# First loads of a hybrid encoder trunk: halves of the RMSNorm shared by two engines, norm weights turned alone, two more warm-up products

### What is the reference?

```python
def rmsnorm(x, g):
    y = x * lax.rsqrt(jnp.mean(x * x, axis=-1, keepdims=True) + EPS)
    return y * g

h = jnp.concatenate([meta, x], axis=1)                       # (16 + 256) x 2048
u = rmsnorm(h, attn_norm)
glu_a, glu_b, qkv, z, beta_logit, decay_logit = split_in_proj(u @ w_in)
y_conv = conformer_conv(glu_a, glu_b, ...)
y_delta = gated_deltanet(qkv, z, beta_logit, decay_logit, ...)
h = h + jnp.concatenate([y_conv, y_delta], axis=-1) @ w_out
u = rmsnorm(h, ffn_norm)
h = h + hier_moe(u, ...)                                     # 32 experts, weights of 12 MB each, float32
out = rmsnorm(h, final_norm)[:, 16:]
```

### What was edited?

- ScalarE, not VectorE, squares meta. Of each tile of x, ScalarE squares and sums the first 1024 columns, VectorE the last 1024; VectorE's sum, divided by D and with EPS added, goes into ScalarE's logarithm as its bias. Then VectorE scales the first half by rstd and ScalarE the second.
- Only attn_norm (16 rows) is turned ahead of meta; the other small vectors (rows 16 to 56) are turned and copied with the convolution weights, at the fourth tile of the projection. TensorE's first turn waits for 2 loads and no longer for 7.
- VectorE's order: meta's copy into uT comes after groups 0 and 1; then groups 4, 2, 6. Meta is turned into bank 1, the groups go through banks 2 to 6.
- One warm-up product of 512 columns is added at the start (6 become 7), one of 256 columns between the two tiles' turns.

```diff
--- before.py
+++ after.py
@@ -165,7 +165,7 @@
 def loads_through(b):
     return sum(2 if BLOCKS[i][0] == "ba" else 1 for i in range(b % 3, b + 1, 3))
 
-N_FIRST, N_ROWS, N_LATER = 7, 3, 10
+N_FIRST, N_ROWS, N_LATER = 2, 8, 10
 
 
 
@@ -197,10 +197,14 @@
 
 SQUARES_AFTER = 7
 
-WARM = 6
-
-
-UT_BY_DVE, UT_BY_ACT = (0, 1, 2, 4, 6), (3, 5, 7)
+WARM = 7
+
+
+UT_BY_DVE, UT_BY_ACT = (0, 1, "meta", 4, 2, 6), (3, 5, 7)
+
+
+def at_dve(i):
+    return UT_BY_DVE.index(i)
 
 GATHER_FIRST = (5, 6, 4, 7)
 
@@ -314,6 +318,8 @@
         coef_s, coef_a, coef_b, coef_o = (small[:, 248 + 4 * i:252 + 4 * i] for i in range(4))
         oo, ro, rq2, lnt = (small[:, 264 + 4 * i:268 + 4 * i] for i in range(4))
         lnq = small[:, 280:284]
+        half_ssq = small[:, 280:282]
+        half_bias = small[:, 282:284]
 
         logit = small[:, 0:72].rearrange("p (t n) -> p t n", t=TT)
         g8 = small[:, 72:88].rearrange("p (t n) -> p t n", t=TT)
@@ -368,6 +374,8 @@
         logit_part = sem("logit_part")
         x_normed = sem("x_normed")
         x_squared = sem("x_squared")
+        m_normed = sem("m_normed")
+        x_half_normed = sem("x_half_normed")
         warm_zeroed = sem("warm_zeroed")
         x_turned = sem("x_turned")
         ut_dve = sem("ut_dve")
@@ -668,28 +676,39 @@
                 mm(banks[7], region_h[:, 0:P], region_h[:, P:P + BANK], start=True, stop=True)
 
             pe.wait_ge(first_loaded, 16 * N_FIRST)
-            tr(banks[7][:, 0:57], rows[0:57, 0:P], ident[0:57, 0:57]).then_inc(cols_turned, 1)
-
-            pe.wait_ge(x_normed, 1)
+            tr(banks[7][:, 0:16], rows[0:16, 0:P], ident[0:16, 0:16]).then_inc(cols_turned, 1)
+
+            def warm(n):
+
+                for _ in range(n):
+                    mm(banks[0][:, 0:256], region_h[:, 0:P], region_h[:, P:P + 256], start=True, stop=True)
+
+            pe.wait_ge(m_normed, 1)
             for k in range(KD):
-                last = tr(banks[6][:, META * k:META * (k + 1)], m_in[:, P * k:P * (k + 1)], ident[0:META, 0:META])
+                last = tr(banks[1][:, META * k:META * (k + 1)], m_in[:, P * k:P * (k + 1)], ident[0:META, 0:META])
             last.then_inc(x_turned, 1)
 
             for i in range(2 * 4):
 
                 t, g = i // 4, i % 4
-                pe.wait_ge(x_normed, 2 + 2 * t + g // 2)
+                if i == 4:
+                    warm(1)
+                if g < 2:
+                    pe.wait_ge(x_normed, 1 + t)
+                else:
+                    pe.wait_ge(x_half_normed, 1 + t)
                 if i >= 5:
 
-                    pe.wait_ge(ut_dve, 2 + UT_BY_DVE.index(i - 5))
+                    pe.wait_ge(ut_dve, 1 + at_dve(i - 5))
                 for k in range(4):
-                    last = tr(bk[1 + i % 5][:, k, :], x_in[:, t, P * (4 * g + k):P * (4 * g + k + 1)], ident)
+                    last = tr(bk[2 + i % 5][:, k, :], x_in[:, t, P * (4 * g + k):P * (4 * g + k + 1)], ident)
                 last.then_inc(x_turned, 1)
 
             def turn_rows():
 
 
                 pe.wait_ge(rows_loaded, 16 * N_ROWS)
+                tr(banks[7][:, 0:57], rows[0:57, 0:P], ident[0:57, 0:57])
                 for i, (n, at) in enumerate(((96, 57), (124, 153), (124, 277))):
                     last = tr(banks[7][:, at:at + n], rows[0:n, P * (i + 1):P * (i + 2)], ident[0:n, 0:n])
                 last.then_inc(cols_turned, 1)
@@ -732,7 +751,7 @@
 
                         for i in (g, 4 + g):
                             if i in UT_BY_DVE:
-                                pe.wait_ge(ut_dve, 2 + UT_BY_DVE.index(i))
+                                pe.wait_ge(ut_dve, max(1 + at_dve(i), 1 + at_dve("meta")))
                             else:
                                 pe.wait_ge(ut_act, 1 + UT_BY_ACT.index(i))
 
@@ -1223,23 +1242,27 @@
                 own.settle()
                 act_fn(rstd[0:m, i:i + 1], lnt[0:m, i:i + 1], ACT.Exp, scale=-0.5).then_inc(rstd_ready, 1)
 
-            rows_of = ((attn_norm, 0), (ffn_norm, 16), (delta_norm_g, 32), (conv_dw_b, 33), (conv_ln_g, 41), (conv_ln_b, 49))
-            loads = [(m_in, meta, meta_loaded), (ident, cst_in[:, 0:P], first_loaded)]
-            loads += [(rows[r:r + a.shape[1] // P, 0:P], a[0].rearrange("(r n) -> r n", n=P), first_loaded) for a, r in rows_of]
-            assert len(loads) == 1 + N_FIRST
-            for dst, src, loaded in loads:
-                act.dma_start(dst, src).then_inc(loaded, 16)
-
-            act.wait_ge(x_squared, 1)
+            rows_of = ((ffn_norm, 16), (delta_norm_g, 32), (conv_dw_b, 33), (conv_ln_g, 41), (conv_ln_b, 49))
+            act.dma_start(m_in, meta).then_inc(meta_loaded, 16)
+            act.dma_start(ident, cst_in[:, 0:P]).then_inc(first_loaded, 16)
+            act.dma_start(rows[0:16, 0:P], attn_norm[0].rearrange("(r n) -> r n", n=P)).then_inc(first_loaded, 16)
+            for a, r in rows_of:
+                act.dma_start(rows[r:r + a.shape[1] // P, 0:P], a[0].rearrange("(r n) -> r n", n=P)).then_inc(rows_loaded, 16)
+
+            act.wait_ge(meta_loaded, 16)
+            own.then(act_fn(region_h[0:META, D:], m_in, ACT.Square, accum_out=ssq[0:META, 0:1]))
+            own.settle()
             rstd_of(0, META)
-            act.wait_ge(x_loaded0, 16)
-            own.then(act_fn(junk, x_in[:, 0, :], ACT.Square, accum_out=ssq[:, 1:2]))
-            own.settle()
-            rstd_of(1, P)
-            act.wait_ge(x_loaded1, 16)
-            own.then(act_fn(region_h[:, D:], x_in[:, 1, :], ACT.Square, accum_out=ssq[:, 2:3]))
-            own.settle()
-            rstd_of(2, P)
+            for t, loaded in enumerate((x_loaded0, x_loaded1)):
+                act.wait_ge(loaded, 16)
+                own.then(act_fn(region_h[:, D:D + D // 2], x_in[:, t, 0:D // 2], ACT.Square, accum_out=ssq[:, t + 1:t + 2]))
+                own.settle()
+                act.wait_ge(x_squared, t + 1)
+                own.then(act_fn(lnt[:, t + 1:t + 2], ssq[:, t + 1:t + 2], ACT.Ln, bias=half_bias[:, t:t + 1], scale=1.0 / D))
+                own.settle()
+                act_fn(rstd[:, t + 1:t + 2], lnt[:, t + 1:t + 2], ACT.Exp, scale=-0.5).then_inc(rstd_ready, 1)
+                act.wait_ge(rstd_ready, 2 + t)
+                act_fn(x_in[:, t, D // 2:], x_in[:, t, D // 2:], ACT.Copy, scale=rstd[:, t + 1:t + 2]).then_inc(x_half_normed, 1)
 
             act.wait_ge(cols_ready, 1)
             for i in UT_BY_ACT:
@@ -1247,7 +1270,7 @@
                 t, g = i // 4, i % 4
                 act.wait_ge(x_turned, 2 + i)
                 for k in range(4):
-                    last = act_fn(uT[:, 4 * g + k, META + P * t:META + P * (t + 1)], bk[1 + i % 5][:, k, :], ACT.Copy,
+                    last = act_fn(uT[:, 4 * g + k, META + P * t:META + P * (t + 1)], bk[2 + i % 5][:, k, :], ACT.Copy,
                                   scale=g_attn[:, 4 * g + k:4 * g + k + 1])
                 last.then_inc(ut_act, 1)
 
@@ -1519,42 +1542,48 @@
                 own.then(ins)
                 own.settle()
 
-            dve.wait_ge(meta_loaded, 16)
-            stt(out=region_h[0:META, D:], in0=m_in, scalar=1.0, in1=m_in, op0=ALU.mult, op1=ALU.mult,
-                accum_out=ssq[0:META, 0:1]).then_inc(x_squared, 1)
-            dve.wait_ge(cols_turned, 1)
-            dve.tensor_copy(cols[:, 0:57], banks[7][:, 0:57]).then_inc(cols_ready, 1)
-            dve.wait_ge(rstd_ready, 1)
-            ts(m_in, m_in, rstd[0:META, 0:1], None, ALU.mult).then_inc(x_normed, 1)
-
-            def normalise(t):
+            def square_half(t):
+
+                dve.wait_ge((x_loaded0, x_loaded1)[t], 16)
+                v = x_in[:, t, D // 2:]
+                step(stt(out=region_h[:, D // 2:D], in0=v, scalar=1.0, in1=v, op0=ALU.mult, op1=ALU.mult,
+                         accum_out=half_ssq[:, t:t + 1]))
+                ts(half_bias[:, t:t + 1], half_ssq[:, t:t + 1], 1.0 / D, EPS, ALU.mult, ALU.add).then_inc(x_squared, 1)
+
+            def normalise_half(t):
 
                 dve.wait_ge(rstd_ready, 2 + t)
-                for half in range(2):
-                    v = x_in[:, t, D // 2 * half:D // 2 * (half + 1)]
-                    ts(v, v, rstd[:, t + 1:t + 2], None, ALU.mult).then_inc(x_normed, 1)
+                v = x_in[:, t, 0:D // 2]
+                ts(v, v, rstd[:, t + 1:t + 2], None, ALU.mult).then_inc(x_normed, 1)
 
             def take_x(i):
 
                 t, g = i // 4, i % 4
                 dve.wait_ge(x_turned, 2 + i)
-                tt(uT[:, 4 * g:4 * g + 4, META + P * t:META + P * (t + 1)], bk[1 + i % 5], b4(g_attn[:, 4 * g:4 * g + 4]), ALU.mult
+                tt(uT[:, 4 * g:4 * g + 4, META + P * t:META + P * (t + 1)], bk[2 + i % 5], b4(g_attn[:, 4 * g:4 * g + 4]), ALU.mult
                    ).then_inc(ut_dve, 1)
 
-            normalise(0)
+            square_half(0)
+            dve.wait_ge(rstd_ready, 1)
+            ts(m_in, m_in, rstd[0:META, 0:1], None, ALU.mult).then_inc(m_normed, 1)
+            normalise_half(0)
```

(14 more changed lines are left out.)

### What did one profiled run look like?

The page is one execution under the profiler, slowest core; times in us unless marked ns, Lnnn a source line. Parts: engine busy times, 40 slices in busy tenths (PEclk is TensorE's granted clock), DMA queues, the critical chain, the costliest instruction groups (busy, mean ns, idle before and its releaser), DMA issues.

```text
span 1560.9 us, 19575 instructions
## 1 busy us (share of the span) xinstructions
PE 1530.8 (98%) x8086; PEld 841.1 (54%) x8086; DVE 523.7 (34%) x1110; ACT 229.5 (15%) x481; POOL 55.6 (4%) x58
## 2 busy tenths in 40 slices
PE   8999999999999999999999999999999999999997
PEld 6888777777876445444344344434434434434432
DVE  2466347743484114131221321321321321321323
ACT  2002313222222203010100100000000000000003
POOL 0000021002020000000000000000000000000000
PEclk9999999999999999999999999999999999999999
DMA  9653331141236036899999999999999999999996
GB/s 349 198 176 129 108 109 55 55 154 63 109 109 244 26 134 278 355 402 423 409 428 429 429 430 427 428 430 429 428 428 429 430 429 427 428 429 429 430 427 263
DMA packets 71160, 479.54 MB, mean 307 GB/s; under 512 B 11681, under 2 KB 20402, under 8 KB 42674
## 3 DMA queue, kind: packets, MB, share of 16 engines
q1 hardware_dynamic: 70816, 478.55, 74.9%
q10 hardware_dynamic: 290, 0.23, 0.1%
HBM read 476.66 MB, written 2.10 MB: 307 GB/s over the span
## 4 chain that ended last, share of the span: by engine, by line
PE 79%; DMA 15%; DVE 3%; ACT 1%; issue 1%; SPq 0%; ACTq 0%; POOL 0%; DVEq 0%
PE bank L1070 24%; PE bank L741 20%; DMA ring<-in_w_up_dram 12%; PE bank L1095 9%; PE bank L889 7%; PE bank L1150 5%; PE bank L1032 5%; DMA ring<-in_w_down_dram 2%; PE bank L1088 1%; PE bank L827 1%; PE bank L810 1%; DVE region_m L1698 1%; PE bank L830 1%; DMA rows<-in_conv_ln_b_dram 0%; PE bank L686 0%
## 5 line engine op out<-in xcount | busy, mean ns | idle before, releaser
L1070 PE MATMUL bank<-ring,region_m 128*64 128x512 f32 x2048 | 453.1, 595 | 3.9 <-DMA ring<-in_w_up_dram 3.8
L741 PE MATMUL bank<-region_u,ring 128*128 128x272 f32 (+2 forms) x1536 | 371.2, 395 | 0.0
L741 PEld LDWEIGHTS bank<-region_u,ring 128*128 128x128 f32 x1536 | 284.9, 191 | 52.8 <-issue 0.9
L1070 PEld LDWEIGHTS bank<-ring,region_m 128*64 128x64 f32 x2048 | 142.2, 137 | 276.9 <-issue 268.4
L1095 PE MATMUL bank<-region_qy,region_s 128*64 128x512 f32 x992 | 218.4, 592 | 0.5 <-issue 0.5
L1095 PEld LDWEIGHTS bank<-region_qy,region_s 128*64 128x64 f32 x992 | 71.6, 137 | 140.7 <-issue 137.8
L1932 DVE TENSOR_TENSOR region_s<-region_s,bank 64x512 f32<-64x512 f32 x32 | 22.1, 692 | 356.5 <-ACT region_s L1436 356.5
L1032 PEld LDWEIGHTS bank<-region_m,region_u 128*128 128x128 f32 x960 | 108.4, 192 | 12.2 <-issue 12.2
L1150 PE MATMUL bank<-region_m 128*128 128x512 f32 x256 | 114.1, 599 | 0.0
L1032 PE MATMUL bank<-region_m,region_u 128*128 128x128 f32 x960 | 111.2, 277 | 0.0
L1698 DVE SCALAR_TENSOR_TENSOR region_m<-region_qy,cols,region_m 128x256 f32<-128x256 f32 x240 | 108.7, 517 | 2.1 <-DVE region_qy L1726 1.0
(11 more groups left out here) (264 smaller groups left out, 827.4 us busy)
## 6 DMA issues: line engine op xcount, KB each, us to landing
region_qy<-in_w_down_dram SPq DMA_DIRECT2D x62, 2048.0 KB, 19.7
ring<-in_w_gate_dram SPq DMA_DIRECT2D x59, 2048.0 KB, 17.2
ring<-in_w_up_dram SPq DMA_DIRECT2D x59, 2048.0 KB, 21.6
ring<-in_w_in_dram SPq DMA_DIRECT2D x40, 1024.0 KB, 7.1
ring<-in_w_out_dram SPq DMA_DIRECT2D x12, 1024.0 KB, 5.4
ring<-in_w_gate_dram SPq DMA_DIRECT2D x9, 1024.0 KB, 7.6
ring<-in_w_up_dram SPq DMA_DIRECT2D x9, 1024.0 KB, 10.2
ring<-in_w_in_dram SPq DMA_DIRECT2D x16, 512.0 KB, 4.9
```

The lines of the kernel that those rows point to most:

```text
L741: last = mm(banks[n % 2][:, 0:width], slot[s][:, 512 * k + P * j:512 * k + P * (j + 1)], uT[:, 4 * g + k, T - width:T], start=g == k == 0, ...
L1070: last = mm(banks[x_][CAP * v:CAP * (v + 1), :], uTe[:, 4 * g + k, CAP * x_:CAP * (x_ + 1)], w_gu[v][:, k0:k0 + 512], start=g == k == 0, s ...
```

### How long did it take before?

| | |
|---|---|
| median of 3 runs | 1562.84 us |
| profiled execution: time, span | 1562.8 us, 1560.9 us |
| PE (TensorE matmul) busy | 1530.8 us, 98% |
| DVE (VectorE) busy | 523.7 us, 34% |
| ACT (ScalarE) busy | 229.5 us, 15% |
| granted TensorE clock, mean | 0.995 of full |
| chain that ended last | PE 79%, DMA 15%, DVE 3%, ACT 1%, issue 1% |
| DMA | 479.54 MB, mean 307 GB/s; 428 to 430 GB/s in most slices from the 18th on |

### What was expected?

TensorE's own work bounds the projection's start: warm-ups to 10.07 us, then 0.3, 1.84, 6.14 and 0.43 give about 18.8, 2.1 us earlier. Less 0.1, net gain 2.0 us: 1560.8 us, range 1559.5 to 1562.2.

### What happened to the run time?

About level: a run takes 0.23% less time than it did.

| | before | after |
|---|---|---|
| median of 7 runs | 1562.84 us (1561.89 to 1563.61) | 1558.57 us (1557.46 to 1561.24) |
| ratio to before | | 0.9977, 95% interval 0.9967 to 0.9987 |
| profiled execution: time, span | 1562.8 us, 1560.9 us | 1558.89 us, 1557.1 us |
| granted TensorE clock, mean | 0.995 | 0.997 |
| PE, DVE, ACT busy | 1530.8, 523.7, 229.5 us | 1528.8, 522.8, 232.3 us |

The ratio of 0.9977 is 3.6 us, and its interval goes from 2.0 to 5.2 us. In two later batches the kernel before took 1562.12 us (33 executions) and 1562.49 us (15), so 4.27 is rather the upper part of what the change brings.

The account below looks back on a forecast made before the run.

Parts of the forecast that it names:

- what is bound: Whole kernel: TensorE runs almost without a gap from 20.94 us, so an earlier projection start passes to the end nearly whole.
- the turn of the other vectors: Inside the projection: the small vectors' turn, moved there from ahead of meta, costs 0.1 us.
- the early part: Ahead of meta's turns: first turn needs two early loads; warm-ups end at 10.07 us, then small turn with hand-over, 0.3.
- the warm-ups: Start of the kernel, TensorE: they ended at 9.21 us; one more costs 0.86 and ends at 10.07.
- the load of the norm weights: Ahead of TensorE's first turn: one of the two loads it needs, said only to be issued early.
- the term of the turns: Ahead of the projection, TensorE: meta 1.84 us, x 6.14 and the product in the middle 0.43.
- the sentence that closed off this way: Ahead of the turns: idle stretches before the old turns did not slow them, and the new ones are shorter.
- a risk on the slow side: At the turns: TensorE's clock falls to 1.2 GHz, turns double, 8.0 us more, time 1568.8; slower by over 0.2%: 0.04.
- TensorE's own work decides: Ahead of the projection: both halves are scaled by about 11 us, a microsecond before TensorE can ask for them.
- those copies: VectorE's copies during the turns just keep up: group 2 is read near 17.9 us, when the last group's turn wants its bank.

### Why was the prediction wrong?

**The main cause of the 4.27 us.** The input projection, behind which everything runs in order, starts 4.56 us earlier (16.38 us, 20.94 before), for two reasons. The larger is TensorE's clock: with the shorter idle stretch ahead of them, the turns of meta and x run at the granted clock 1.00 (2.4 GHz), where the old ones ran at 0.50 (1.2 GHz) until the last microsecond. This is shown by itself: the kernel before with nothing but three more products of zeros, which keep TensorE busy until shortly before the turns, kept the clock at 1.00, started its projection at 18.78 us, 2.16 earlier, and took 1560.49 us. Its interval (0.9982 to 1.0) just reaches no gain, but its trace leaves no doubt on the rate: 16 turns of x in 1.98 us, where the kernel before needs 6.14 for 32. And the kernel after with one product of zeros at the start instead of seven lost 3.45 us of the start and nearly all of the gain: meta and the first tile turned at half rate, projection at 19.83 us, 1561.29 us. The other reason is the schedule: meta's turns begin at 10.26 us instead of 12.96, since the first turn waits for two early loads and VectorE no longer copies columns ahead of scaling meta. The two help each other, so their shares depend on which is counted first: the clock is worth 2.16 us of the start in the old schedule and 3.45 in the new one (0.26 us of which is a first turn that began later, 10.43 us and not 10.17, as its load landed later), the schedule 1.11 us at the low clock and 2.40 at the full one.

**Right: what is bound.** The forecast said that an earlier start of the projection passes to the end nearly whole. The lead was 4.56 us at its start, 4.21 when the experts' products begin and 4.27 in the medians (3.8 between the two profiled spans). One small term was off: the turn of the other vectors, which comes back inside the projection, was forecast at 0.1 us and costs 0.35.

**Right, but for its pieces: the early part.** Meta's turns were forecast to begin near 10.4 us and began at 10.26. The pieces were off by little and in both directions: the warm-ups ended at 9.55 us and not 10.07, and then the load of the norm weights, of which the forecast had only said that it is issued early, landed at 10.13 and held the first turn. That it mattered is shown by waiting for all seven loads again: the first turn came at 11.38 us, and the kernel took 1560.65 us.

**Wrong: the term of the turns.** The forecast took 1.84 us for meta and 6.14 for x from the trace of the kernel before and carried them over, 8.41 us with the added product. From meta's first turn to the projection the kernel after takes 6.12 us. The 2.3 us between them are nearly the whole miss (18.8 forecast, 16.38 measured). The numbers were read rightly, but they were durations at the 1.2 GHz level (all but the last microsecond), and the change removed the reason for that level. The sign was in the trace of the kernel before already: in the stretch 13 to 19 us the granted clock is 0.50, and a record of a turn lasts 421 ns there.

**Wrong: the sentence that closed off this way.** The forecast said that the idle stretches before the old turns did not slow them, and took this as a reason that the clock would not fall in the new kernel either. They did slow them: TensorE was idle for 3.5 of the 3.75 us from 9.21 to 12.96, and at 13 us the granted clock was 0.50. So the clock was held to be a risk on the slow side, when it was a gain on the fast side. The price put on that risk, 8.0 us for turns that double, was wrong with it: the durations that were to double held the low level already. The share of 9 tenths that the overview shows for the clock averages a slice of 39 us; some seven slow microseconds at the start don't show in it.

**Wrong in consequence: TensorE's own work decides.** The forecast had TensorE's own products set the start of the projection. With turns at full rate VectorE is the limit: the last group's turn waits 0.69 us for VectorE's copy of group 2, and the chain runs through VectorE from 10.44 to 15.62 us. The forecast saw those copies end at 17.9 us, just in time for slow turns; the fast turns handed the limit to them. It is here that sharing squares and scaling between ScalarE and VectorE counts, by 0.68 us of the start: with whole tiles on ScalarE again the projection started at 17.06 us, and the kernel took 1559.6 us.

**What stays open.** Whether the two added products bring anything in the new order. Without them the profiled execution showed the clock falling in the midst of the turns and the projection 1.24 us later, yet the medians are alike (ratios to before 0.9978 without, 0.9977 with), and so are the mean granted clocks of all executions (0.9971 and 0.9967). What the new order of VectorE's copies, the new banks and the move of meta's squares to ScalarE are worth was not tried apart from the rest.

The Trainium skill, page "TensorE: Matmul & The Clock Gate", section "Part 1: The HAM clock gate", describes the gate as driven by how busy the engine has been recently, with 1.2 GHz for idle and 2.4 GHz for busy. The traces agree: 421 ns for a record of a turn after the long idle stretch, 272 ns after the short one. By that rule the old turns had to be suspected of the low level as soon as the idle time ahead of them was counted.

### What carries over to other kernels?

Before a duration on TensorE is carried into a forecast, read the granted clock of exactly that stretch, and count the idle time ahead of it; a change that closes that idle time can make the work behind it faster, and not only earlier. A gap of 1.7 us in front of short work was enough in two profiled executions here to lose 1.2 to 1.5 us. Products of zeros up to the moment of the first real operand are a cheap remedy to try: three of them brought the start of the projection 2.16 us forward in the old schedule, and two brought nothing that the medians show in the new one. A small load that the first operation waits for can cost more than its delay: with all seven loads awaited it was 1.21 us by itself and 1.47 more, by the fall of the clock. When an engine gets faster, follow the chain anew, since the next limit (here VectorE's copies) may stand only tenths behind.

### What did the hardware show beyond this?

- The clock did not fall when TensorE stopped, but later, and also in the midst of new work: with the added products left out, TensorE took up the turns at 10.30 us after 1.75 us of idling, and the granted clock fell at about 11.7 us; with the first turn waiting for all seven small loads it took them up at 11.38, after 1.72 us of idling, and the clock fell at about 12.2. In both it was back at 1.00 before the projection started.
- A fall of the clock also stands far from the start, between 260 and 280 us, in five of the seven kernels measured here, by their profiled executions (mean granted clock 0.83 from 260 to 270 us in the kernel after, 0.95 and then 0.88 from 260 to 280 in the kernel before), and in the other two (without the added products, and with one warm-up product) there is none. It may be a part of the spread between executions; no run here shows that.
- The granted clock in the stretches doesn't show the low level that this kernel begins with. With one warm-up product instead of seven the column says 1.00 throughout, while meta and the first tile were turned at the low rate:

```profile
12.50:16.00 3.50, 3.50 (x17) 3.50 (x18) 2.28 (x4) 1.62 (x3) 0.00 (x0) 1.00 1.05 386
```

and one of its records lasts as long as in the kernel before (minimum, median, maximum in ns):

```profile
L704 PE MATMUL bank<-cst,region_qy x16: 421/421/474, 12.3 to 15.6; 128*128 128x128 f32 x16
```

where the kernel after has

```profile
L704 PE MATMUL bank<-cst,region_qy x16: 272/272/328, 11.3 to 13.0; 128*128 128x128 f32 x16
```

So the duration of a known operation is the surer sign. The Trainium skill, page "TensorE: Matmul & The Clock Gate", section "Part 1: The HAM clock gate", warns that the trace events of this gate have been observed to be unreliable; the rows above agree, 1.00 in the column beside records of 421 ns.
